# Expert jobs with the order gate, gate, up, down, down, up, and the plain float32 down granule loaded two places later

## The chip, the cores and the metric

The kernel runs on one core of a Trainium2 chip. The metric is the device time of one execution in microseconds. The median of three runs of the kernel before is 1560.11 us (1559.3 to 1567.89).

## The reference

The program is an encoder trunk of two pre-norm residual layers over 256 tokens of width 1024. Each layer mixes tokens (windowed grouped attention on one half, a two-dimensional Fourier transform on the other) and then channels. The channel mixer is a dense SwiGLU in the first layer and, in the second, the top 2 of 8 experts:

```python
def swiglu(h, w_gate, w_up, w_down):
    return (jax.nn.silu(h @ w_gate) * (h @ w_up)) @ w_down

def moe_swiglu(h, w_router, e_gate, e_up, e_down):
    ...
    top_vals, top_idx = lax.top_k(logits, TOP_K)
    top_w = jax.nn.softmax(top_vals, axis=-1)
    gates = jnp.sum(jax.nn.one_hot(top_idx, N_EXPERTS, dtype=jnp.float32) * top_w[..., None], axis=1)
    out = jnp.zeros_like(t)
    for e in range(N_EXPERTS):
        out = out + gates[:, e:e + 1].astype(t.dtype) * swiglu(t, e_gate[e], e_up[e], e_down[e])
```

The hidden width of each SwiGLU is 3584, and all of it is float32. The change touches the experts.

## The kernel before

**Jobs.** The router makes a table of expert jobs; each has at most 128 tokens of one expert, gathered by a matmul with a selection matrix and scattered back likewise. With these inputs there are nine. Every job streams the expert's three weight matrices from HBM in 42 granules of 128 x 2048 float32 (1 MB): per chunk of 512 hidden columns two granules each of gate, up and down (`JF` = 7 chunks).

**Split.** A float32 weight is multiplied as a sum of two parts. ScalarE copies a granule from its raw slot, rounded to `whi` (L956, `split_hi`); VectorE subtracts that from the raw granule and writes the rest to `wlo` (L1257 called from `split_lo`, L1259). Both have `SPL` = 3 slots. TensorE then multiplies both (L496). The semaphore `lo_ready` counts granules that are split, `w_used` those that TensorE has used.

**Two kinds of job.** In a wide job (over 64 tokens) each 128 x 512 block takes three matmuls, and all granules are split (`swiglu`, L706). In a packed job (up to 64 tokens) the high and low part of the tokens lie side by side, so a block takes two matmuls (`packed`, L760); results are folded by a small matmul (`fold_T`, cst,zs in the rows), and the first down granule of a chunk is not split: `down_full` (L791) multiplies it as plain float32 straight from its raw slot (raw,zs in the rows). In each kind the two down granules of chunk j are used one chunk later than its gate and up granules. From the second chunk on, the order of places in a job is gate, gate, down, down, up, up: places 4 and 5 are the gate halves of chunk 1, 6 and 7 the down halves of chunk 0, 8 and 9 the up halves of chunk 1, and so on with a period of 6. Places 40 and 41 are the last down granules.

**Slots.** Places 0 to 5 of a job go to five other tiles that are free by then (`near_raw`; place 5 reuses the first, once that is split). From place 6 on the six slots of `raw` are used in turn: place 6 in slot 0, place 7 in slot 1, and so on. SyncE issues all loads from one queue, in the order of the places (`job_start`, L381, for places 0 to 11, `job_rest`, L401, for the others). Ahead of a load it waits with `slot_free` (L308) until the slot's last granule is split. As the plain granule isn't split, there is `used_raw` (L312) for slot 0: the load waits until TensorE has used it, and all loads behind it wait as well. In a packed job one split counts for two places, so `lo_ready` passes the plain granule with the granule behind it.

**Order of splits.** The engines' programs are written out by hand. In a packed chunk (`packed` on ScalarE, L1155, and on VectorE, L1601) ScalarE copies the up result (`up_copy`, L1166), splits place 7, rounds the activation (`act_hi`), copies the gate result (`gate_copy`, L1161), splits 8, 9, 10, 11 and applies silu. VectorE computes the activation (`act_full`), splits 7, writes the low part (`act_lo`) and splits 8 to 11. The split of place i must not start before TensorE has used place i - 3, whose slot of `whi` it takes.

Of the kernel before, what the change touches and what calls it, by code (L numbers as in the profile page):

```python
# [27 lines left out]
P = 128  # L28
# [12 lines left out]
JF = FF // 512  # L41
# [40 lines left out]
def build_trunk(nc, x, positions, norm_mix, w_in, q_norm, k_norm, sink, w_fmix, g_attn_out,  # L82
                g_fourier_out, w_out, norm_ffn, ffn_gate, ffn_up, ffn_down, w_router,
                e_gate, e_up, e_down, consts, out):
    with ExitStack() as ctx:
# [218 lines left out]
        def _(sp):  # L304
# [71 lines left out]

            def lap_srcs(w, L):
                wg, wu, wd = w
                return [down_gran(wd, L - 1, 0), down_gran(wd, L - 1, 1), up_gran(wu, L, 0), up_gran(wu, L, 1)]

            def job_start(n, w):  # L381
                wg, wu, wd = w
                base = n * JOBG + moe_base
                for i, s in enumerate([up_gran(w_, j, h) for w_, j in ((wg, 0), (wu, 0), (wg, 1)) for h in range(2)]):
                    if isinstance(n, int):
                        if i == 0:
                            sp.wait_ge(h_s, 20)
# [7 lines left out]
                for i, s in enumerate(lap_srcs(w, 1) + [up_gran(wg, 2, 0), up_gran(wg, 2, 1)]):  # L395
                    sp.wait_ge(lo_ready, base - RAW + i + 1)
                    if i == 0 and not isinstance(n, int):
                        sp.wait_ge(w_used, base - RAW + 1)
                    put(i, s)

            def job_rest(n, w):  # L401
                wg, wu, wd = w
                base = n * JOBG + moe_base
                with sp.Fori(0, LAPS - 2) as j:
                    for i, s in enumerate(lap_srcs(w, j + 2) + [up_gran(wg, j + 3, 0), up_gran(wg, j + 3, 1)]):
                        slot_free(base + 2 * RAW + j * 6 + i)
                        if i == 0:
                            used_raw(base + 2 * RAW + j * 6)
                        put(i, s)
                for i, s in enumerate(lap_srcs(w, LAPS) + [down_gran(wd, JF - 1, 0), down_gran(wd, JF - 1, 1)]):  # L410
                    slot_free(base + LAPS * RAW + i)
                    if i == 0:
                        used_raw(base + LAPS * RAW)
                    put(i, s)

            def expert_of(n):
# [77 lines left out]
        def _(pe):  # L494
# [190 lines left out]
            def act_T(f, tiles, step):  # L685

                for t in range(tiles):
                    pe.wait_ge(f.act, step * 2 + (t + 1) * (2 // tiles))
                    for b in range(4):
                        m = nc.tensor.transpose(bank[2 + t][:, b * P:(b + 1) * P], down_rows(actg[:, t, :], b), ident)  # L690
                    m.then_inc(f.T, 2 // tiles)

            def down(f, tiles, step, g, slot, half, first, last):
# [12 lines left out]
            def swiglu(f, tiles, lhi, llo, base, slot0, n7, after_gate0=None, before_last=None, y_free=None,  # L706
# [25 lines left out]
                body(0, True)  # L732
                with pe.Fori(1, JF - 1) as j:
# [26 lines left out]
            def packed(base, lap, n7, after_gate0, before_last, y_free, tokens):  # L760
# [29 lines left out]

                def down_full(j, first):  # L791

                    pe.wait_ge(landed[0], (lap + j + 2) * 16)
                    pe.wait_ge(mo.lo, (n7 + j) * 2 + 1)
                    for b in range(2):
                        for c in range(2):
                            m = mm(bank[4 + c][:], actf[:, b, :], raw[:, 0, (2 * b + c) * 512:(2 * b + c + 1) * 512],
                                   first and b == 0, False)
                    m.then_inc(w_used, 1)

# [31 lines left out]
                body(0, True)  # L832
# [110 lines left out]
        def _(act):  # L943
# [140 lines left out]
            def actT_hi(f, tiles, step):  # L1084
                for t in range(tiles):
                    act.wait_ge(f.T, step * 2 + (t + 1) * (2 // tiles))
                    nc.scalar.activation(actThi[:, t].rearrange("p b s -> p (b s)"), bank[2 + t][:],  # L1087
                                         ACT.Copy).then_inc(f.hi, 2 // tiles)

            def swiglu(f, tiles, base, off0, granule, n7, start=None, before_last=None, done=0):  # L1090
# [64 lines left out]
            def packed(base, granule, n7, start, before_last):  # L1155
# [43 lines left out]
                up_copy(j, base + j * 6 + 4)  # L1199
                sp_(7, j, 2)  # L1200
                act_hi(j, 2)
                gate_copy(j + 1, base + j * 6 + 6)
                sp_(8, j)
                sp_(9, j, granules=base + j * 6 + 6)
                sp_(10, j)
                silu(j + 1)
                up_copy(JF - 1, base + JOBG - 2)
                sp_(11, j)
# [37 lines left out]
        def _(dve):  # L1246
# [211 lines left out]
            def actT_lo(f, tiles, step):  # L1458
                for t in range(tiles):
                    dve.wait_ge(f.hi, step * 2 + (t + 1) * (2 // tiles))  # L1460
                    tt(actTlo[:, t].rearrange("p b s -> p (b s)"), bank[2 + t][:],
                       actThi[:, t].rearrange("p b s -> p (b s)").bitcast(F32), ALU.subtract).then_inc(f.lo, 2 // tiles)

            def swiglu(f, tiles, base, off0, granule, n7, start=None, middle=(), before_last=None, done=0):
# [136 lines left out]
            def packed(base, granule, n7, start, middle, before_last):  # L1601
# [15 lines left out]
                       ALU.subtract).then_inc(mo.lo, 1)  # L1617

                def chunk(j, middle=None):
                    act_full(j)  # L1620
                    sp_(7, j, 2)
                    act_lo(j, 2)
                    sp_(8, j)
                    sp_(9, j)
                    if middle:
                        middle()
# [10 lines left out]
                with dve.Fori(len(middle), JF - 2) as j:  # L1637
                    chunk(j)
                j = JF - 2
                act_full(j)  # L1640
                sp_(7, j, 2)
                act_lo(j, 2)
                for i in (8, 9, 10):
                    sp_(i, j)
                act_full(j + 1)
                act_lo(j + 1, 0)
# [116 lines left out]
```

## Time and profile before

| | before |
|---|---|
| median of 3 runs | 1560.11 us |
| profiled execution | 1559.41 us |
| its span | 1557.5 us |
| TensorE busy | 1486.6 us (95%) |
| VectorE busy | 1141.4 us (73%) |
| ScalarE busy | 969.8 us (62%) |
| HBM read | 464.84 MB, 299 GB/s over the span |
| expert jobs | from about 470 us to the end |

The profiled execution is taken by the hardware profiler; its span is the time between the first and the last instruction. Busy time of TensorE is modelled for the ends of matmuls, so a full share doesn't mean that it runs at its peak. The granted clock was 0.99 of full speed over the span. A timeline row has start, duration, engine, line, operation, output and input, and in brackets the idle time ahead of it with what ended it. Shares over the whole span mix the mixing layers, in which the DMA engines are half idle, with the expert jobs, in which they are nearly full, so the argument is made from windows inside the jobs.

### The profile page before, as it was taken

The page shows a single profiled execution, that of the slowest core. Times are in us where ns is not written, and L with a number is a line of the kernel's source. Part 1 is how long each engine was busy: PE and PEld are TensorE (multiplying, and loading weights), DVE is VectorE, ACT ScalarE, POOL GpSimd, SP SyncE. Part 2 cuts the span into 40 slices and gives each one's busy share as a digit, 9 for nine tenths or more (in the row PEclk, how much of TensorE's full clock was granted, in tenths as well). Part 3 has the DMA queues.
Part 4 walks back from the last instruction along what each step waited for, and adds up shares of the span by engine and source line. Part 5 has one row for each costly group of instructions (what it writes and reads, how often), then busy time and mean ns, then how long its engine had stood idle before and what let it go on. Part 6 is the DMA issues. An engine that isn't in the chain of part 4 may idle for free.

```text
span 1557.5 us, 20108 instructions
## 1 busy us (share of the span) xinstructions
PE 1486.6 (95%) x6756; PEld 1160.1 (74%) x6757; DVE 1141.4 (73%) x926; ACT 969.8 (62%) x888; POOL 11.4 (1%) x24
## 2 busy tenths in 40 slices
PE   7989999999889999999999999999999999999998
PEld 5778888877776676777887887776677888677676
DVE  4665445445757878878887987887887987877877
ACT  4654333444626766776775776677676776777775
POOL 0010000000000000000000000000000000000000
PEclk9999999999979999999999999999999999999999
DMA  9365555551063999998997899799999899799995
GB/s 336 105 120 213 192 188 187 187 166 69 33 262 119 396 400 348 398 399 331 370 374 291 334 374 389 299 398 394 364 401 393 321 369 380 297 397 395 366 396 224
DMA packets 180561, 466.26 MB, mean 299 GB/s; under 512 B 7447, under 2 KB 9623, under 8 KB 162488
## 3 DMA queue, kind: packets, MB, share of 16 engines
q1 hardware_dynamic: 179408, 462.66, 79.1%
q0 software_dynamic: 1120, 3.25, 1.5%
q8 instruction: 16, 0.26, 0.1%
q14 instruction: 9, 0.07, 0.0%
q10 hardware_dynamic: 8, 0.00, 0.0%
HBM read 464.84 MB, written 1.05 MB: 299 GB/s over the span
## 4 chain that ended last, share of the span: by engine, by line
PE 65%; DVE 14%; DMA 7%; issue 7%; ACT 6%; DVEq 0%; SPq 0%; ACTq 0%
PE bank L496 63%; DVE wlo L1257 10%; ACT whi L956 5%; DMA raw<-in_e_down_dram 4%; DMA raw<-in_e_gate_dram 3%; DVE xs L1257 2%; PE bank L690 1%; DVE hT L1257 1%; PE bank L519 1%; DVE probs L1257 0%; DVE probs L1590 0%; ACT hT L994 0%; DVE actT L1257 0%; PE bank L638 0%; ACT probs L1055 0%
## 5 line engine op out<-in xcount | busy, mean ns | idle before, releaser
L1257 DVE TENSOR_TENSOR wlo<-raw,whi 128x2048 fp32r<-128x2048 f32 (+1 forms) x349 | 791.9, 2284 | 216.2 <-ACT whi L956 214.7
L956 ACT ACTIVATE whi<-raw 128x2048 fp32r<-128x2048 f32 x347 | 660.9, 1914 | 276.6 <-PE bank L496 195.1
L496 PE MATMUL bank<-whi,hT 128*128 128x512 f32 (+1 forms) x2112 | 735.3, 399 | 38.6 <-DVE wlo L1257 30.7
L496 PE MATMUL bank<-wlo,hT 128*128 128x512 f32 (+1 forms) x1392 | 543.5, 390 | 0.0
L496 PEld LDWEIGHTS bank<-whi,hT 128*128 128x128 f32 x2112 | 400.0, 190 | 145.4 <-DVE wlo L1257 43.6
L496 PEld LDWEIGHTS bank<-wlo,hT 128*128 128x128 f32 x1392 | 264.8, 190 | 50.9 <-issue 2.1
L496 PE MATMUL bank<-whi,actT 128*128 128x512 f32 x752 | 265.5, 407 | 3.9 <-DVE actT L1257 3.8
L496 PE MATMUL bank<-wlo,actT 128*128 128x512 f32 x472 | 185.5, 393 | 0.0
L496 PEld LDWEIGHTS bank<-whi,actT 128*128 128x128 f32 x752 | 141.2, 188 | 48.9 <-issue 9.9
L496 PE MATMUL bank<-raw,zs 128*128 128x512 f32 x288 | 129.4, 592 | 0.0
L496 PEld LDWEIGHTS bank<-cst,zs 128*128 128x128 f32 x704 | 97.6, 196 | 13.6 <-issue 7.7
L496 PEld LDWEIGHTS bank<-wlo,actT 128*128 128x128 f32 x472 | 88.7, 188 | 23.2 <-issue 5.5
L496 PE MATMUL bank<-cst,zs 128*128 128x64 f32 (+1 forms) x704 | 101.6, 288 | 0.0
L496 PEld LDWEIGHTS bank<-raw,zs 128*128 128x128 f32 x288 | 54.5, 189 | 54.6 <-issue 51.8
L1257 DVE TENSOR_TENSOR wlo<-side,whi 128x2048 fp32r<-128x2048 f32 x18 | 41.2, 2287 | 23.7 <-ACT whi L956 23.7
L1087 ACT ACTIVATE actT<-bank 128x512 fp32r<-128x512 f32 x35 | 20.3, 598 | 58.1 <-PE bank L690 58.1
L1100 ACT ACTIVATE probs<-bank 128x512 f32<-128x512 f32 x35 | 20.2, 598 | 42.8 <-PE bank L496 42.8
L1257 DVE TENSOR_TENSOR wlo<-probsT,whi 128x2048 fp32r<-128x2048 f32 x19 | 43.4, 2283 | 2.7 <-ACT whi L956 2.7
L1257 DVE TENSOR_TENSOR zs<-bank,zs 128x256 f32<-128x256 f32 x42 | 17.8, 424 | 37.1 <-PE bank L496 37.1
L496 PE MATMUL bank<-probs 128*128 128x512 f32 (+2 forms) x86 | 40.3, 610 | 4.6 <-DMA probs<-in_norm_mix_dram 3.2
L496 PE MATMUL bank<-probs,hs 128*128 128x128 f32 x320 | 41.0, 284 | 3.3 <-DVE probs L1583 3.3
L956 ACT ACTIVATE whi<-probsT 128x2048 fp32r<-128x2048 f32 x19 | 36.3, 1912 | 11.6 <-PE bank L496 11.6
(155 smaller groups left out, 792.3 us busy)
## 6 DMA issues: line engine op xcount, KB each, us to landing
raw<-in_e_down_dram SPq DMA_DIRECT2D x126, 1024.0 KB, 7.1
raw<-in_e_up_dram SPq DMA_DIRECT2D x108, 1024.0 KB, 10.0
raw<-in_e_gate_dram SPq DMA_DIRECT2D x90, 1024.0 KB, 10.1
probsT<-in_e_gate_dram SPq DMA_DIRECT2D x18, 1024.0 KB, 6.6
raw<-in_ffn_gate_dram SPq DMA_DIRECT2D x14, 1024.0 KB, 5.0
raw<-in_ffn_up_dram SPq DMA_DIRECT2D x14, 1024.0 KB, 5.0
raw<-in_ffn_down_dram SPq DMA_DIRECT2D x14, 1024.0 KB, 4.8
raw<-in_w_in_dram SPq DMA_DIRECT2D x9, 1024.0 KB, 5.3
```

The lines of the kernel that those rows point to most:

```text
L496: return nc.tensor.matmul(o, a, b, start=start, stop=stop)
L519: m = nc.tensor.transpose(bank[i][:, k * P:(k + 1) * P], hs[:, t, at_:at_ + P], ident)
L690: m = nc.tensor.transpose(bank[2 + t][:, b * P:(b + 1) * P], down_rows(actg[:, t, :], b), ident)
L956: nc.scalar.activation(whi[:, off % SPL, :], src, ACT.Copy).then_inc(hi_ready, count)
L1087: nc.scalar.activation(actThi[:, t].rearrange("p b s -> p (b s)"), bank[2 + t][:], ACT.Copy).then_inc(f.hi, 2 // tiles)
L1100: nc.scalar.activation(actg[:, t, :], bank[t][:], ACT.Silu).then_inc(f.silu, 2 // tiles)
L1257: return nc.vector.tensor_tensor(o, a, b, op)
```

## The change

The order of places in a chunk becomes gate, gate, up, down, down, up, in both kinds of expert job. Places 6, 7, 8 and 9 are then up 0, down 0, down 1, up 1, and the plain granule lies in slot 1. The new `plain_later` lets SyncE issue slots 0, 2, 3, 1, 4, 5 in this order, so that the plain granule's load goes out behind that of up 1, which TensorE uses two places later. The wait for TensorE's use moves from slot 0 to slot 1. TensorE's, ScalarE's and VectorE's programs follow the new order of use; waits are adapted to it. The transposes of a wide job go to bank 3 instead of bank 2, since the up product, which starts in bank 2, now comes ahead of the down products. The dense layer keeps its order.

```diff
             def lap_srcs(w, L):
                 wg, wu, wd = w
-                return [down_gran(wd, L - 1, 0), down_gran(wd, L - 1, 1), up_gran(wu, L, 0), up_gran(wu, L, 1)]
+                return [up_gran(wu, L, 0), down_gran(wd, L - 1, 0), down_gran(wd, L - 1, 1), up_gran(wu, L, 1)]
+
+            def plain_later(lap):
+                return [(i, lap[i]) for i in (0, 2, 3, 1, 4, 5)]
...
-                    for i, s in enumerate(lap_srcs(w, j + 2) + [up_gran(wg, j + 3, 0), up_gran(wg, j + 3, 1)]):
+                    for i, s in plain_later(lap_srcs(w, j + 2) + [up_gran(wg, j + 3, 0), up_gran(wg, j + 3, 1)]):
                         slot_free(base + 2 * RAW + j * 6 + i)
-                        if i == 0:
-                            used_raw(base + 2 * RAW + j * 6)
+                        if i == 1:
+                            used_raw(base + 2 * RAW + j * 6 + 1)
                         put(i, s)
...
-                        m = nc.tensor.transpose(bank[2 + t][:, b * P:(b + 1) * P], down_rows(actg[:, t, :], b), ident)
+                        m = nc.tensor.transpose(bank[4 - tiles + t][:, b * P:(b + 1) * P], down_rows(actg[:, t, :], b), ident)
...
+                    at_ = 2 if f is dn else 3
+                    if f is mo:
+                        pe_up(b + 2, 6, 0)
                     if first and y_free:
                         y_free()
-                    down(f, tiles, n7 + j, b + 2, s(6), 0, first, False)
-                    down(f, tiles, n7 + j, b + 3, s(7), 1, False, False)
-                    pe_up(b + 4, 8, 0)
+                    down(f, tiles, n7 + j, b + at_, s(4 + at_), 0, first, False)
+                    down(f, tiles, n7 + j, b + at_ + 1, s(5 + at_), 1, False, False)
+                    if f is dn:
+                        pe_up(b + 4, 8, 0)
                     pe_up(b + 5, 9, 1)
...
-                    pe.wait_ge(landed[0], (lap + j + 2) * 16)
+                    pe.wait_ge(landed[1], (lap + j + 2) * 16)
...
                     proj(g + 1, 5, 1, 0)
+                    proj(g + 2, 6, 0, 2)
                     if first:
                         y_free()
                     down_full(j, first)
-                    down_split(j, g + 3, 7, 1, False)
-                    proj(g + 4, 8, 0, 2)
+                    down_split(j, g + 4, 8, 1, False)
                     gate_T(j + 1)
                     proj(g + 5, 9, 1, 2)
...
                     up_copy(j, base + j * 6 + 4)
-                    sp_(7, j, 2)
+                    sp_(6, j)
+                    sp_(8, j, 2)
+                    gate_copy(j + 1, base + j * 6 + 6)
                     act_hi(j, 2)
-                    gate_copy(j + 1, base + j * 6 + 6)
-                    sp_(8, j)
-                    sp_(9, j, granules=base + j * 6 + 6)
-                    sp_(10, j)
+                    sp_(9, j)
+                    sp_(10, j, granules=base + j * 6 + 5)
                     sp_(11, j)
...
                 def chunk(j, middle=None):
+                    sp_(6, j)
                     act_full(j)
-                    sp_(7, j, 2)
+                    sp_(8, j, 2)
                     act_lo(j, 2)
-                    sp_(8, j)
                     sp_(9, j)
```

## Rows read from the trace of the kernel before

**Rows 1.** The page's head: span, and busy time by engine (share of the span, instructions).

```profile
span 1557.5 us, 20108 instructions
PE 1486.6 (95%) x6756; PEld 1160.1 (74%) x6757; DVE 1141.4 (73%) x926; ACT 969.8 (62%) x888; POOL 11.4 (1%) x24
```

**Rows 2.** Windows: a packed chunk and a stretch of a wide job.

```profile
core 0: us, PE busy (x) PEld busy (x) DVE busy (x) ACT busy (x) POOL busy (x), PEclk, DMA share, GB/s
540.20:556.00 15.80, 15.09 (x65) 10.69 (x64) 12.06 (x8) 10.99 (x10) 0.00 (x0) 1.00 1.04 398
754.00:773.00 19.00, 19.00 (x86) 15.78 (x85) 16.89 (x10) 14.16 (x9) 0.00 (x0) 1.00 0.98 370
```

**Rows 3.** Timeline, ScalarE: splits that waited for a landing, first packed job.

```profile
515.92 1.92 ACT L956 ACTIVATE whi<-raw 128x2048 fp32r<-128x2048 f32 x1 [0.75 <-DMA raw<-in_e_gate_dram]
...
560.67 1.92 ACT L956 ACTIVATE whi<-raw 128x2048 fp32r<-128x2048 f32 x1 [0.93 <-DMA raw<-in_e_gate_dram]
563.36 1.92 ACT L956 ACTIVATE whi<-raw 128x2048 fp32r<-128x2048 f32 x1 [0.78 <-DMA raw<-in_e_gate_dram]
568.36 1.92 ACT L956 ACTIVATE whi<-raw 128x2048 fp32r<-128x2048 f32 x1 [2.33 <-DMA raw<-in_e_down_dram]
...
576.19 1.92 ACT L956 ACTIVATE whi<-raw 128x2048 fp32r<-128x2048 f32 x1 [0.65 <-DMA raw<-in_e_down_dram]
```

**Rows 4.** Timeline, SyncE's queue: loads issued in the first three jobs.

```profile
496.19 1.03 SPq L319 DMA_DIRECT2D raw<-in_e_down_dram  x2
...
590.07 0.37 SPq L319 DMA_DIRECT2D probsT<-in_e_gate_dram  x1
...
611.82 1.02 SPq L319 DMA_DIRECT2D raw<-in_e_down_dram  x2
...
704.24 0.37 SPq L319 DMA_DIRECT2D probsT<-in_e_gate_dram  x1
```

**Rows 5.** Timeline, ScalarE: up copy and first ring split, second job.

```profile
602.62 0.58 ACT L1169 ACTIVATE zs<-bank 128x512 f32<-128x512 f32 x1
604.77 1.91 ACT L956 ACTIVATE whi<-raw 128x2048 fp32r<-128x2048 f32 x1 [1.57 <-PE bank L496]
```

**Rows 6.** Timeline, VectorE: split of place 5, second job.

```profile
603.62 2.28 DVE L1257 TENSOR_TENSOR wlo<-probsT,whi 128x2048 fp32r<-128x2048 f32 x1
```

**Rows 7.** Timeline, TensorE: second gate granule, plain granule and the fold, second job.

```profile
605.95 0.50 PE L496 MATMUL bank<-whi,hT 128*128 128x512 f32 x1 [0.39 <-DVE wlo L1257]
...
607.90 3.59 PE L496 MATMUL bank<-raw,zs 128*128 128x512 f32 x8
...
615.01 1.04 PE L496 MATMUL bank<-cst,zs 128*128 128x64 f32 x8
```

**Rows 8.** DMA issues near 590.1, 611.8, 621.0: size, us to landing.

```profile
probsT<-in_e_gate_dram SPq DMA_DIRECT2D x1, 1024.0 KB, 5.8
...
raw<-in_e_down_dram SPq DMA_DIRECT2D x1, 1024.0 KB, 4.8
...
raw<-in_e_gate_dram SPq DMA_DIRECT2D x1, 1024.0 KB, 9.1
```

**Rows 9.** Timeline, TensorE: last full chunk of the first packed job.

```profile
564.96 0.50 PE L496 MATMUL bank<-whi,hT 128*128 128x512 f32 x1 [0.52 <-DVE wlo L1257]
...
569.69 3.59 PE L496 MATMUL bank<-raw,zs 128*128 128x512 f32 x8
...
577.19 1.04 PE L496 MATMUL bank<-cst,zs 128*128 128x64 f32 x8
...
579.97 1.95 PE L496 MATMUL bank<-probs,hs 128*128 128x128 f32 x16
```

**Rows 10.** Timelines of a wide chunk: SyncE's queue, ScalarE, VectorE, TensorE.

```profile
765.25 2.54 SPq L319 DMA_DIRECT2D raw<-in_e_up_dram  x2
...
775.14 1.91 ACT L956 ACTIVATE whi<-raw 128x2048 fp32r<-128x2048 f32 x1
...
777.08 2.29 DVE L1257 TENSOR_TENSOR wlo<-raw,whi 128x2048 fp32r<-128x2048 f32 x1 [0.92 <-ACT whi L956]
...
777.19 0.40 PE L496 MATMUL bank<-whi,actT 128*128 128x512 f32 x1
...
782.69 0.39 PE L496 MATMUL bank<-whi,hT 128*128 128x512 f32 x1
```

More of the change, by code:

```diff
@@ L394, in job_start @@
                     load(near_raw[i % NSLOT], s, near_landed[i % NSLOT])
-                for i, s in enumerate(lap_srcs(w, 1) + [up_gran(wg, 2, 0), up_gran(wg, 2, 1)]):
+                for i, s in plain_later(lap_srcs(w, 1) + [up_gran(wg, 2, 0), up_gran(wg, 2, 1)]):
                     sp.wait_ge(lo_ready, base - RAW + i + 1)
-                    if i == 0 and not isinstance(n, int):
-                        sp.wait_ge(w_used, base - RAW + 1)
+                    if i == 1 and not isinstance(n, int):
+                        sp.wait_ge(w_used, base - RAW + 2)
                     put(i, s)
@@ L404, in job_rest @@
                 with sp.Fori(0, LAPS - 2) as j:
-                    for i, s in enumerate(lap_srcs(w, j + 2) + [up_gran(wg, j + 3, 0), up_gran(wg, j + 3, 1)]):
+                    for i, s in plain_later(lap_srcs(w, j + 2) + [up_gran(wg, j + 3, 0), up_gran(wg, j + 3, 1)]):
                         slot_free(base + 2 * RAW + j * 6 + i)
-                        if i == 0:
-                            used_raw(base + 2 * RAW + j * 6)
+                        if i == 1:
+                            used_raw(base + 2 * RAW + j * 6 + 1)
                         put(i, s)
-                for i, s in enumerate(lap_srcs(w, LAPS) + [down_gran(wd, JF - 1, 0), down_gran(wd, JF - 1, 1)]):
+                for i, s in plain_later(lap_srcs(w, LAPS) + [down_gran(wd, JF - 1, 0), down_gran(wd, JF - 1, 1)]):
                     slot_free(base + LAPS * RAW + i)
-                    if i == 0:
-                        used_raw(base + LAPS * RAW)
+                    if i == 1:
+                        used_raw(base + LAPS * RAW + 1)
                     put(i, s)
@@ L796, in down_full @@
                         for c in range(2):
-                            m = mm(bank[4 + c][:], actf[:, b, :], raw[:, 0, (2 * b + c) * 512:(2 * b + c + 1) * 512],
+                            m = mm(bank[4 + c][:], actf[:, b, :], raw[:, 1, (2 * b + c) * 512:(2 * b + c + 1) * 512],
                                    first and b == 0, False)
@@ L1086, in actT_hi @@
                     act.wait_ge(f.T, step * 2 + (t + 1) * (2 // tiles))
-                    nc.scalar.activation(actThi[:, t].rearrange("p b s -> p (b s)"), bank[2 + t][:],
+                    nc.scalar.activation(actThi[:, t].rearrange("p b s -> p (b s)"), bank[4 - tiles + t][:],
                                          ACT.Copy).then_inc(f.hi, 2 // tiles)
@@ L1199, in packed @@
                 up_copy(j, base + j * 6 + 4)
-                sp_(7, j, 2)
+                sp_(6, j)
+                sp_(8, j, 2)
+                gate_copy(j + 1, base + j * 6 + 6)
                 act_hi(j, 2)
-                gate_copy(j + 1, base + j * 6 + 6)
-                sp_(8, j)
-                sp_(9, j, granules=base + j * 6 + 6)
-                sp_(10, j)
+                sp_(9, j)
+                sp_(10, j, granules=base + j * 6 + 5)
                 silu(j + 1)
@@ L1460, in actT_lo @@
                     dve.wait_ge(f.hi, step * 2 + (t + 1) * (2 // tiles))
-                    tt(actTlo[:, t].rearrange("p b s -> p (b s)"), bank[2 + t][:],
+                    tt(actTlo[:, t].rearrange("p b s -> p (b s)"), bank[4 - tiles + t][:],
                        actThi[:, t].rearrange("p b s -> p (b s)").bitcast(F32), ALU.subtract).then_inc(f.lo, 2 // tiles)
@@ L1619, in chunk @@
                 def chunk(j, middle=None):
+                    sp_(6, j)
                     act_full(j)
-                    sp_(7, j, 2)
+                    sp_(8, j, 2)
                     act_lo(j, 2)
-                    sp_(8, j)
                     sp_(9, j)
@@ L1639, in packed @@
                 j = JF - 2
+                sp_(6, j)
                 act_full(j)
-                sp_(7, j, 2)
+                sp_(8, j, 2)
                 act_lo(j, 2)
-                for i in (8, 9, 10):
+                for i in (9, 10):
                     sp_(i, j)
```

## The prediction

> **What bounds the kernel now.** The page gives a span of 1557.5 us with TensorE busy for 95% of it [rows 1]. That share hides which resource paces each job, so I read the windows next. In the packed kind of expert job one 15.8 us window, one chunk of six granules, moves 398 GB/s with a DMA share of 1.04, while TensorE is busy for 15.09 us. In the wide kind a 19 us window moves 370 GB/s and TensorE has no gap [rows 2]. A granule is 128 x 2048 x 4 bytes, 1.049 MB, so six at 398 GB/s take 15.8 us: a packed chunk is as long as its transfers. The trace has six packed jobs and three wide ones, in the order P P W W P P W P P.
>
> Then I read, in a packed job, what ScalarE's split waits for: from the middle of the job on it is a landing [rows 3]. The gate halves start 2.69 us apart (560.67, 563.36), and 5.0 us later the second of the two down granules: about 2.7 us for a gate or up granule and 2.5 for a down one.
>
> At the start of every job it is otherwise. All slots are full, and the queue holds its next load until the plain down granule of the first chunk is used. In the second job it resumes at 611.82 [rows 4]. So three things must be priced: this resumption, the end of a packed job, and the slack of a wide one.
>
> **The start of a packed job.** I follow the second job and name granules by their place. Places 6 to 9 were down 0 (plain), down 1, up 0, up 1 and become up 0, down 0 (plain), down 1, up 1.
> - Slot 0 is then free when up 0 has been split. Its ScalarE half can begin when the up values are copied, 602.62 + 0.58 = 603.2 [rows 5], instead of 604.77, since it needs the buffer freed one place earlier. VectorE ends its split of place 5 at 603.62 + 2.28 = 605.9 [rows 6]; one more of 2.2 us gives 608.1, and the load is issued at 608.3 instead of 611.82: 3.5 us earlier.
> - Slot 2 follows when place 8 has been split. That split starts after the second gate granule, on which TensorE works from 605.95 to 607.9 [rows 7], hence at 608.1, takes 1.9 us on ScalarE and 2.3 on VectorE (as in [rows 10]), and lets the load go at 612.6. A down granule landed 4.8 us after its issue on an idle queue [rows 8], so this one lands at 617.4.
> - Slot 3 needs place 9. Its split waits for TensorE's up 0 (608.1 to 610.0) and two small ScalarE copies, so it runs 610.9 to 612.8 on ScalarE and to 615.3 on VectorE; issue 615.5. It lands 2.7 us after 617.4, or 5.8 us after its issue, which is what a nearly idle queue gave a gate granule [rows 8]: 620.1 to 621.3.
> - The plain granule is issued right behind it. Its wait is over: TensorE has used the old one by about 613.4. It lands at 622.6 to 623.8, and the two gate granules 5.4 us later, at 628.0 to 629.2.
> - Before, the second of them was issued at 620.95 and landed 9.1 us later, at 630.05 [rows 8]. The transfers are thus ahead by 0.9 to 2.0 us from here on; I take 1.5, the middle. The 3.5 us don't survive, because the next two loads still depend on splits which come no earlier.
>
> In the first job the second gate granule's split had to wait for its landing until 515.9 [rows 3]. Its resumption, 496.19, lies 115.6 us ahead of the second job's [rows 4]; moved back by that, the new landings are 512.4 to 513.6, so the gain is 2.3 to 3.5 us, and I take 2.9. The four other packed jobs are taken as the second. Sum of the starts: 5 x 1.5 + 2.9 = 10.4 us.
>
> **The middle.** Nothing is won where transfers set the pace. TensorE's own chunk is 15.0 us from 564.96 to 579.97 [rows 9], gaps included, under 15.8. All loads of the new order come at least 5 us ahead of their turn, so the queue stays full. Whether alternating the 2 KB rows of up granules with the 8 KB rows of down ones changes the rate isn't in the trace. Before, they alternate once per lap, after the change twice; I take nothing, and 0.1 us either way in each of some 30 laps, 3 us, for the range.
>
> **The end of a packed job.** Here the price is paid. Let L be the landing of place 40, the first of the last two down granules, 576.1 [rows 3]. Before, TensorE runs without a DMA wait from the gate granule at 564.96 and starts the next job's gather at 579.97, L + 3.9 [rows 9]. After, the plain granule of the last full chunk lands just ahead of place 40, at L - 2.45. Behind it TensorE still has the plain granule, down 1, the fold and up 1. The plain granule and the split one behind it take 5.2 us: the 7.1 us from 607.90 to the fold at 615.01 hold these two and the up granule, of 1.9 us like the gate granule ahead of them [rows 7]. Fold and up 1 take 2.8 us (577.19 to 579.97) [rows 9]. With 0.1 us from landing to start that is L - 2.35 + 5.2 + 2.8 = L + 5.65: 1.75 us later. Everything to the next job's first split hangs on this chain (fold, gather, the last two down granules, the split of near granule 0), and SP's next load waits for that split: it was issued at 590.07, L + 13.9 [rows 4]. It lies at the end of the transfers in flight, so its delay is not covered: 6 x 1.75 = 10.5 us.
>
> Together the packed jobs give -10.4 + 10.5 = +0.1 us.
>
> **The wide jobs.** TensorE is the bound, so the earlier release of slot 0 brings nothing. What can cost is the later load of slot 1, which here is an ordinary split granule. In the lap of 765 us the load of slot 2 goes out at 765.25, that of slot 3 about 2.2 us later, and slot 1's would follow 0.6 later, at 768.0 [rows 10]. From the landings [rows 8]: slot 2 lands at 765.25 + 4.8 = 770.05, slot 3 at 772.8 to 773.2, slot 1 at 775.2 to 775.7. Its split starts at 775.14 today and VectorE is through at 777.08 + 2.29 = 779.37, while TensorE comes to it at 777.19 + 2.75 = 779.94 (two granules take the 5.50 us to 782.69) [rows 10]. So 0.57 us are to spare and a landing up to about 775.7 costs nothing: it just fits. I take 0 for it, and for the range up to 0.5 us in each of 5 laps of 3 jobs, 7.5 us. The new bank of the transposes and the earlier up granule add no instruction.
>
> In the Trainium skill, "DMA: Bandwidth & Descriptors", section "Rules for kernel authors", the advice is to issue a DMA early and wait for it late; the edit issues one granule later, against that. The same page's section "Anatomy of one DMA" puts a fixed 2.0 us on each transfer besides its bytes at 436 GB/s; an estimate from it is 4.4 us for this granule, where the trace has 4.8, and it would put the wide landing 0.4 us earlier, inside the spare time.
>
> **The sum** against the profiled execution's own 1559.41 us: +0.1 + 0 = 1559.5. That execution lies 0.7 us under the median of 1560.11, so I state 1560.
>
> **Rivals.**
> - Faster, 1549.6: the starts gain their 10.4 us and the ends don't pay, because TensorE's chain behind the last plain granule overlaps the transfers more than I think (for example if the near granules are still in flight when the next load is issued). For it: 590.07 lies within about 2 us of the point where the transfers run out. Against it: the gather waits for exactly this chain. If transfers were not the bound in the middle either, three laps per job could gain 0.4 us each, 7 us, which ends at 1552.
> - Slower, 1567 to 1575: the wide jobs starve at slot 1. The mechanism is the landing after 775.7 in the table above; 0.5 us late gives 15 x 0.5 = 7.5 us, 1.0 us late gives 15. It decides from 0.57 us. For it: my landing touches the limit. Against: on a queue with gaps landings were as short as 4.8 us. A packed job that pays at its end and gains nothing at its start ends at 1570 too.
> - The edit doesn't do what it says: SP still stops behind a use of TensorE before the queue has run dry, and the first load of a job goes out no earlier. Then the time is 1559 to 1562, within no change.
>
> **Chances.** Wash as computed, or no effect: 0.60, with its own range 1555 to 1565. Faster rival: 0.22. Slower rival: 0.18. For the range of 8 in 10 I take 1549 to 1569: the low end is the faster rival, the high end the slower one with a little over 0.5 us. The bound of 0.5% (7.8 us), about what a measurement of this kernel can tell from no change, gives faster 0.22, same 0.60, slower 0.18.
>
> **What would show it.** In the second job SP's first load of the loop starts 3.5 us nearer to the job's start. The second gate granule's landing is 1.5 us nearer. TensorE's plain group in the last full chunk waits for a down landing, by 2 us, and the gather of the next job starts 5.65 us, not 3.9, after the landing of place 40. Wide chunks stay at 17.15 us, and their splits show no DMA wait above 0.6 us. I am wrong if packed jobs get shorter than 113 us each (from the load at 590.07 to its like in the next job, 704.24, it is 114.2 today [rows 4]), or if a wide chunk lengthens.

## The result, and the profile after

| | before | after |
|---|---|---|
| median | 1559.61 us (20 runs) | 1568.13 us (20 runs) |
| lowest to highest | 1556.6 to 1568.23 | 1563.15 to 1576.8 |
| ratio, 95% interval | | 1.0050 [1.0036, 1.0063] |
| profiled execution | 1559.41 us | 1565.69 us |
| its span | 1557.5 us | 1563.8 us |

The change makes the kernel 0.5% slower, 8.5 us, inside the range of 1549 to 1569 but not the case that I took as the likeliest. Executions of every kernel, of the one before too, fall in two groups some 8 us apart, by the clock granted to TensorE ahead of the expert jobs and in the first of them, so I compare the lengths of jobs inside the profiled executions, and medians of those executions whose mean granted clock was 0.991 or more.

The page's head answers to [rows 1]. TensorE is busy for 5.4 us more and the span is 6.3 us longer; no share moves by a point.

```profile
span 1563.8 us, 20102 instructions
PE 1492.0 (95%) x6756; PEld 1158.2 (74%) x6757; DVE 1136.2 (73%) x926; ACT 964.0 (62%) x888; POOL 11.5 (1%) x24
```

So I cut the time at the jobs. A job begins where ScalarE makes the second of its two copies of the gathered tokens (hT<-bank). These are that copy at the end of the fourth job before (first fence) and after (second fence); the fourth job began at 827.45 before and 827.75 after.

```profile
957.10 0.63 ACT L1148 ACTIVATE hT<-bank 128x512 fp32r<-128x512 f32 x1 [1.13 <-PE bank L496]
```

```profile
961.73 0.63 ACT L1155 ACTIVATE hT<-bank 128x512 fp32r<-128x512 f32 x1 [1.13 <-PE bank L499]
```

957.10 - 827.45 = 129.65 us became 961.73 - 827.75 = 133.98 us. All nine, in their order (the ninth ends the span and is 13.0 and 12.9 us beyond its listed end):

| | P | P | W | W | P | P | W | P | P | all |
|---|---|---|---|---|---|---|---|---|---|---|
| before | 115.70 | 114.18 | 128.59 | 129.65 | 115.08 | 114.20 | 128.60 | 115.12 | 114.42 | 1075.54 |
| after | 113.90 | 114.76 | 129.90 | 133.98 | 115.11 | 114.57 | 129.40 | 115.30 | 114.76 | 1081.68 |
| difference | -1.80 | +0.58 | +1.31 | +4.33 | +0.03 | +0.37 | +0.80 | +0.18 | +0.34 | +6.14 |

The three wide jobs give +6.4 us, five packed ones +1.5 and the first -1.8. That is 6.1 of the 6.3 us. The time went into the wide jobs, whose splits waited for nothing that mattered before.

**A wide chunk after.** The chunks of a wide job are counted from one copy of the transposed activation (L1094) to the next: 17.15 us each before, and 16.77 for the sixth and last. In the fourth job after they are 17.16, 17.92, 18.17, 17.88 and 18.68 us, and 17.07 for the last; in the third 17.15 to 17.59, in the seventh 17.16 to 17.59. The third chunk of the fourth job shows how. First SyncE's queue, with the loads of slots 2, 3 and 1 in this order, beside 765.25 in [rows 10]:

```profile
878.78 0.35 SPq L319 DMA_DIRECT2D raw<-in_e_down_dram  x1
880.88 0.37 SPq L319 DMA_DIRECT2D raw<-in_e_up_dram  x1
881.62 0.34 SPq L319 DMA_DIRECT2D raw<-in_e_down_dram  x1
```

and from the DMA view, the time from issue to landing of each of the three:

```profile
raw<-in_e_down_dram SPq DMA_DIRECT2D x1, 1024.0 KB, 5.0
...
raw<-in_e_up_dram SPq DMA_DIRECT2D x1, 1024.0 KB, 6.6
...
raw<-in_e_down_dram SPq DMA_DIRECT2D x1, 1024.0 KB, 8.4
```

They land at 883.8, 887.5 and 890.0. Then ScalarE's timeline: the activation copy ahead of the split of 775.14 in [rows 10] (first fence), and after, the activation copy, the split of slot 1 and the next activation copy (second fence):

```profile
774.65 0.60 ACT L1087 ACTIVATE actT<-bank 128x512 fp32r<-128x512 f32 x1 [1.41 <-PE bank L690]
```

```profile
888.21 0.60 ACT L1094 ACTIVATE actT<-bank 128x512 fp32r<-128x512 f32 x1 [1.41 <-PE bank L693]
890.14 1.92 ACT L963 ACTIVATE whi<-raw 128x2048 fp32r<-128x2048 f32 x1 [1.33 <-DMA raw<-in_e_down_dram]
...
906.38 0.60 ACT L1094 ACTIVATE actT<-bank 128x512 fp32r<-128x512 f32 x1 [1.41 <-PE bank L693]
```

VectorE follows, and TensorE behind it:

```profile
892.09 4.58 DVE L1264 TENSOR_TENSOR wlo<-raw,whi 128x2048 fp32r<-128x2048 f32 x2 [2.19 <-ACT whi L963]
```

```profile
894.43 0.50 PE L499 MATMUL bank<-whi,actT 128*128 128x512 f32 x1 [0.73 <-DVE wlo L1264]
```

The reader should see one chain. On time the split starts 775.14 - 774.65 = 0.49 us after the copy. Here it starts 890.14 - 888.21 = 1.93 us after it, when the granule is there: 1.44 us late, of which ScalarE's row shows 1.33 as idle time. VectorE's first granule is done at 892.09 + 2.29 = 894.38. TensorE has idled for 0.73 us and starts at 894.43. The chunk takes 906.38 - 888.21 = 18.17 us, 1.02 longer than before. So 1.44 - 1.02 = 0.42 us of the lateness were covered, and the rest was paid. The same reading holds in the 13 laps of this execution that grew by more than 0.05 us: each grew by the lateness of its split less 0.42 to 0.45 us. (A lap is one turn through the six slots; a wide job has five of them from place 12 on.) In the waits view over the span, the landing of a down granule holds up ScalarE 21 times, 16.5 us in all (sum, times, longest):

```profile
ACT whi L963 <- DMA raw<-in_e_down_dram: 16.5, 21, 1.9
ACT whi L963 <- DMA raw<-in_e_gate_dram: 5.5, 7, 1.1
PE bank L499 <- DMA raw<-in_e_down_dram: 4.3, 10, 0.6
```

The same view for the stretch of the third and fourth job (698 to 957 us), and for that of the seventh (1192 to 1320 us):

```profile
ACT whi L963 <- DMA raw<-in_e_down_dram: 8.9, 10, 1.9
...
ACT whi L963 <- DMA raw<-in_e_down_dram: 2.4, 5, 0.8
```

These are 15 waits, one in each of five laps of three jobs, 11.3 us in all. As a row shows 0.11 us less than the lateness, each wait costs what it has above some 0.32 us: 11.3 - 15 x 0.32 = 6.5 us, which is the 6.4 us of the table. Before, the same stretches have no wait of ScalarE for a down granule.

**A packed job after.** In the second job, SyncE's loads, which answer to [rows 4]:

```profile
588.47 0.37 SPq L319 DMA_DIRECT2D probsT<-in_e_gate_dram  x1
...
606.77 0.38 SPq L319 DMA_DIRECT2D raw<-in_e_up_dram  x1
611.13 0.34 SPq L319 DMA_DIRECT2D raw<-in_e_down_dram  x1
613.44 0.37 SPq L319 DMA_DIRECT2D raw<-in_e_up_dram  x1
614.17 0.35 SPq L319 DMA_DIRECT2D raw<-in_e_down_dram  x1
616.96 2.51 SPq L319 DMA_DIRECT2D raw<-in_e_gate_dram  x2
```

The first load of the loop goes out 18.30 us after the job's first load, where it was 611.82 - 590.07 = 21.75: 3.45 us earlier. The second gate granule is issued at 619.1, and the DMA view has its landing:

```profile
raw<-in_e_gate_dram SPq DMA_DIRECT2D x1, 1024.0 KB, 8.0
```

That is 627.1, 38.6 us after 588.47; before, it was 40.0 (630.05 - 590.07). At the end of this job stand ScalarE's split of place 40 and TensorE's plain group and gather, first before, then after:

```profile
690.36 1.92 ACT L956 ACTIVATE whi<-raw 128x2048 fp32r<-128x2048 f32 x1 [0.63 <-DMA raw<-in_e_down_dram]
...
694.14 1.95 PE L496 MATMUL bank<-probs,hs 128*128 128x128 f32 x16
```

```profile
687.46 1.91 ACT L963 ACTIVATE whi<-raw 128x2048 fp32r<-128x2048 f32 x1 [0.85 <-DMA raw<-in_e_down_dram]
...
684.99 3.69 PE L499 MATMUL bank<-raw,zs 128*128 128x512 f32 x8 [0.48 <-DMA raw<-in_e_down_dram]
...
693.13 1.95 PE L499 MATMUL bank<-probs,hs 128*128 128x128 f32 x16
```

With L taken 0.08 us ahead of the split, the gather comes at 694.14 - 690.28 = L + 3.9 before and 693.13 - 687.38 = L + 5.75 after. From the job's first load to L it takes 100.2 us before and 98.9 after, and to the gather 104.1 and 104.7: the gain of the start is lost at the end.

### The profile page after: what moved, and what is told of

It is laid out like the page before. It is cut to its first block, busy times and chain, and to the rows that moved or that the text cites. A ratio compares the mean times of both kernels' runs of the same rounds, so it can differ in the third digit from the quotient of the medians.

```text
span 1563.8 us, 20102 instructions
## 1 busy us (share of the span) xinstructions
PE 1492.0 (95%) x6756; PEld 1158.2 (74%) x6757; DVE 1136.2 (73%) x926; ACT 964.0 (62%) x888; POOL 11.5 (1%) x24
## 4 chain that ended last, share of the span: by engine, by line
PE 64%; DVE 13%; issue 8%; DMA 7%; ACT 7%; SPq 0%; DVEq 0%; ACTq 0%
PE bank L499 63%; DVE wlo L1264 9%; DMA raw<-in_e_down_dram 7%; ACT whi L963 5%; DVE xs L1264 1%; PE bank L693 1%; DVE hT L1264 1%; DMA raw<-in_w_in_dram 1%; DVE actT L1264 0%; DVE probs L1264 0%; PE bank L522 0%; SPq L319 0%; ACT hT L1001 0%; PE bank L641 0%; ACT probs L1062 0%
## 5 line engine op out<-in xcount | busy, mean ns | idle before, releaser
L499 PEld LDWEIGHTS bank<-whi,hT 128*128 128x128 f32 x2112 | 399.7, 190 | 139.7 <-DVE wlo L1264 38.6
L499 PE MATMUL bank<-whi,actT 128*128 128x512 f32 x752 | 270.4, 414 | 7.3 <-DVE actT L1264 3.8
L1094 ACT ACTIVATE actT<-bank 128x512 fp32r<-128x512 f32 x35 | 20.3, 598 | 58.1 <-PE bank L693 58.1
L499 PEld LDWEIGHTS bank<-probs,hs 128*128 128x128 f32 x320 | 40.6, 203 | 4.1 <-DVE probs L1590 3.4
L1176 ACT ACTIVATE zs<-bank 128x512 f32<-128x512 f32 x42 | 25.1, 598 | 29.0 <-PE bank L499 29.0
```

The source lines that it names most:

```text
L499: return nc.tensor.matmul(o, a, b, start=start, stop=stop)
L1176: nc.scalar.activation(ucopy, bank[2][:], ACT.Copy).then_inc(mo.act, 2)
```

## The experiments

My theory after the result: both kinds of job do what is priced above, and only the late load of slot 1 in wide jobs costs time. Rivals: the new order of use (with the other bank of the transposes) slows the wide jobs by itself; or packed jobs carry the loss in a way that one profile hides. Here is what the jobs of every profiled execution took, three wide ones and the packed ones but for the first. The first is left out because the clock ahead of it moves it: it took 118.1 to 118.6 us in e1, e2 and e7 and 116.45 in e8, whose executions had the lower clock there, and 113.9 to 116.2 in the others. The last column is the median of the executions with a mean granted clock of 0.991 or more, and their number; for the kernel before it covers three sets of runs beside the experiments.

| kernel | load order of slots, wide / packed | 3 W, us | 5 P, us | ratio of times to before | at the higher clock, us |
|---|---|---|---|---|---|
| before | in order, old order of use | 386.84 | 573.0 | | 1558.5 to 1559.0 (53) |
| after | 0 2 3 1 4 5 | 393.28 | 574.5 | 1.0050 [1.0036, 1.0063] | 1566.8 (11) |
| after_again | the same | 395.84 | 573.78 | 1.0056 [1.0031, 1.0082] | 1568.3 (6) |
| e1_in_order | in order | 386.9 | 572.81 | 1.0011 [0.9988, 1.0034] | 1558.4 (4) |
| e2_wide_in_order | in order / 0 2 3 1 4 5 | 386.9 | 573.58 | 1.0003 [0.9983, 1.0022] | 1560.3 (7) |
| e3_packed_in_order | 0 2 3 1 4 5 / in order | 392.01 | 572.72 | 1.0023 [1.0002, 1.0045] | 1562.5 (6) |
| e4_three_later | 0 2 3 4 1 5 | 444.63 | 594.1 | 1.0491 [1.0466, 1.0516] | none |
| e5_one_later | 0 2 1 3 4 5 | 386.89 | 569.82 | 0.9978 [0.9955, 1.0001] | 1555.2 (8) |
| e5_again | the same | 386.89 | 570.99 | 0.9989 [0.9971, 1.0007] | 1555.5 (8) |
| e6_one_later_packed | in order / 0 2 1 3 4 5 | 386.9 | 570.46 | 0.9972 [0.9951, 0.9993] | 1555.0 (9) |
| e7_load_only | 1 2 0 3 4 5, old order of use | 400.85 | 578.55 | 1.0118 [1.0082, 1.0154] | 1577.2 (2) |
| e8_first_lap | in order / see below | 386.86 | 569.2 | 0.9974 [0.9958, 0.9990] | 1553.3 (5) |

**The order of use alone (e1_in_order).**

```diff
             def plain_later(lap):
-                return [(i, lap[i]) for i in (0, 2, 3, 1, 4, 5)]
+                return [(i, lap[i]) for i in (0, 1, 2, 3, 4, 5)]
```

> The new order of use, but all slots loaded in the order of their places, 0 to 5, in every job. Theory (the late load of slot 1 starves the wide jobs, and in packed jobs it costs at the end what it gives at the start): wide jobs go back to about 129.6 us (chunks of 17.16 us, no split waits for a down landing), 6.4 us less than the changed kernel's profile over the three; in packed jobs the gather of the next job starts about 4.2 us after the landing of place 40 instead of 5.8, and of the 1.4 us that the start gained about 1.1 stay, so each is 1.3 us shorter. Time about 1554, 14 us under the changed kernel and 5 under the one before. Rival A (the new order of use or the new bank slows wide jobs): they keep chunks of over 17.3 us, time 1561. Rival B (only the start of packed jobs matters, and the in-order wait brings the old start back): packed jobs longer than before the change by 0 to 1 us, time 1560.

The wide jobs are back at 386.9 us, so the new order of use and the bank cost them nothing; that rival has fallen. The packed jobs are 1.7 us shorter in all than after, 0.3 each where 1.3 was expected, so the expected time of 1554 wasn't reached either. The second job's rows (first load, split of place 40, gather) say why:

```profile
598.42 0.37 SPq L319 DMA_DIRECT2D probsT<-in_e_gate_dram  x1
...
698.23 1.92 ACT L963 ACTIVATE whi<-raw 128x2048 fp32r<-128x2048 f32 x1 [0.57 <-DMA raw<-in_e_down_dram]
...
702.44 1.95 PE L499 MATMUL bank<-probs,hs 128*128 128x128 f32 x16
```

The end is paid back (698.15 + 4.3), but first load to L takes 99.7 us, between before (100.2) and after (98.9): the order of use alone keeps only 0.5 of the start's 1.3 us. The median, 1566.45 us, looks like after's because eight of its twelve executions had a mean granted clock of 0.986 or 0.987; the other four, at 0.991, have the 1558.4 of the table. Windows of one stretch ahead of the jobs, whose code is the same, show it in the profiled executions, before and then this kernel (after the length, busy time by engine, then granted clock, DMA share, GB/s):

```profile
395.00:415.00 20.00, 16.97 (x126) 15.17 (x124) 16.73 (x26) 16.30 (x44) 0.00 (x0) 1.00 0.00 1
```

```profile
395.00:415.00 20.00, 17.96 (x84) 15.13 (x85) 12.86 (x19) 12.26 (x29) 0.00 (x0) 0.73 0.00 0
```

1.00 is the level of 2.4 GHz; 0.73 is a stretch with part of it at 1.2 GHz. TensorE has records for 17 to 18 of 20 us in both. The jobs begin at 468.98 us before and 474.92 here, and the first job takes 115.70 and 118.11 us: these are the 8 us.

**Late only in one kind of job (e2_wide_in_order, e3_packed_in_order).** SyncE reads the kind of the job and takes the order from it, for the five laps from place 12 on; e3 swaps the two tuples. Places 6 to 11, which are loaded ahead of this branch, keep the order 0 2 3 1 4 5 in every job of both kernels.

```diff
-            def job_rest(n, w):
+            def laps(n, w, places):
...
+            def job_rest(n, w):
+                wide = read_wide(sp, n)
+                with sp.If(wide == 1):
+                    laps(n, w, (0, 1, 2, 3, 4, 5))
+                with sp.Else():
+                    laps(n, w, (0, 2, 3, 1, 4, 5))
```

> SyncE reads a job's kind and loads the laps of a wide job in order; packed jobs keep the late load of slot 1. Theory: wide chunks back to 17.16 us, packed jobs as in the changed kernel: 6.4 us less than the changed kernel's profile, about 1559 to 1562. Rival A (order of use or bank): wide chunks stay long, no change from the changed kernel, 1566 to 1568.

> The mirror image: laps of packed jobs are loaded in order, wide jobs keep the late load of slot 1. Theory: wide jobs as long as in the changed kernel (131 to 132 us each), packed jobs 1.3 us shorter each: 8 us less than the changed kernel, about 1560. Rival B (the late load helps packed jobs): they get longer, and the time is at or over the changed kernel's 1568.

Late in packed jobs alone, the kernel is as fast as before (1.0003) with its wide jobs at 386.9 us, so the late load in places 6 to 11 costs a wide job nothing. Late in wide jobs alone, these take 392.0 us, +5.2, and packed ones stay as in e1. So most of the loss lies in the wide jobs and comes from the late load. The medians, 1561.26 and 1565.60 us, have ratios whose intervals overlap; at the higher clock e2 has 1558.9 to 1561.5 us and e3 1561.2 to 1564.5. There e2 stands 1.9 us above e1, with seven and four executions, so late in packed jobs seems to cost a little as well.

**After once more (after_again).**

> The changed kernel once more, beside the others on one chip. Nine times of the job starts in its profile: wide jobs longer than before by 6 us over the three (1.3, 4.3 and 0.8 in its first profile), packed jobs by 0.1 to 0.6 us each. 1567 in runs whose TensorE clock wasn't lowered just ahead of the jobs.

It measures 1569.29 us, ratio 1.0056. Its wide jobs take 395.84 us, +9.0, in another spread: 131.29, 132.67 and 131.88 us instead of 129.90, 133.98 and 129.40. Here 14 laps waited, and those that grew by more than 0.05 us again did so by the lateness of their split less 0.42 to 0.45 us. The wide cost is thus 6.4 to 9.0 us, and which job pays how much changes between executions. Its packed jobs take 573.78 us, +0.8, and the first one 115.68, as before.

**One place further (e4_three_later).**

```diff
-                return [(i, lap[i]) for i in (0, 2, 3, 1, 4, 5)]
+                return [(i, lap[i]) for i in (0, 2, 3, 4, 1, 5)]
```

> The suspected cause taken further: slot 1 is loaded three places later, behind slot 4, in every job. Theory: in wide jobs the landing that misses by up to 1.5 us now misses by 2.7 us more (one gate granule), in each of 15 laps, so 40 us more; in packed jobs the plain granule lands behind place 40, so the ends come 2.5 us later, 15 us over six. Time about 1615 to 1625. Rival A (order of use or bank): no more than a few us over the changed kernel.

The time is 1639.98 us, above what I expected. Wide jobs take 57.8 us more than before, 3.9 in each of 15 laps, and the packed ones 21 us. ScalarE's splits of slot 1 in two successive wide chunks, and the waits view:

```profile
901.06 1.91 ACT L963 ACTIVATE whi<-raw 128x2048 fp32r<-128x2048 f32 x1 [3.49 <-DMA raw<-in_e_down_dram]
...
922.08 1.91 ACT L963 ACTIVATE whi<-raw 128x2048 fp32r<-128x2048 f32 x1 [2.76 <-DMA raw<-in_e_down_dram]
```

```profile
ACT whi L963 <- DMA raw<-in_e_down_dram: 44.6, 15, 3.8
...
PE bank L499 <- DMA raw<-in_e_down_dram: 18.2, 28, 1.8
```

Fifteen waits of ScalarE, 3.0 us on the mean and 3.8 at most. In the wide jobs the cost over the place of the load is 0 (one place), 0.4 to 0.6 us per lap (two) and 3.9 (three): a threshold and then a steep climb, as of a landing against a deadline. I had taken the wide jobs at about +40 us, and the waits give that: 44.6 - 15 x 0.32 = 39.8 us. The other 18 come with the granted clock. It was 1.00 in the late wide chunks of the kernels before and after; here it was in four of the 15 only, and these last 19.50 to 19.62 us, which is 17.15 and their lateness less 0.43 to 0.44 us. The other eleven had 0.85 to 0.92 and last 20.48 to 23.28 us. Two successive chunks of the fourth job, from copy to copy (lengths, busy time by engine, granted clock, DMA share, GB/s):

```profile
896.97:918.72 21.75, 18.87 (x78) 15.23 (x77) 16.23 (x15) 12.35 (x9) 0.00 (x0) 0.92 0.81 304
918.72:938.30 19.58, 17.43 (x78) 14.18 (x77) 14.75 (x9) 12.36 (x9) 0.00 (x0) 1.00 0.84 317
```

In the first, TensorE idled for 2.88 us before the late granule and the clock was lower behind the gap; in the second it idled for 2.15 us and the clock stayed.

**One place less (e5_one_later, e5_again).**

```diff
-                return [(i, lap[i]) for i in (0, 2, 3, 1, 4, 5)]
+                return [(i, lap[i]) for i in (0, 2, 1, 3, 4, 5)]
```

> The new order of use with slot 1 loaded one place later, ahead of slot 3 instead of behind it: 0, 2, 1, 3, 4, 5. Theory: in wide jobs slot 1 is issued at the split of place 8 and lands about 5 us earlier than in the changed kernel, ahead of its use: wide chunks of 17.16 us, 386.9 us for the three jobs. In packed jobs the plain granule lands 2.7 us earlier, so that TensorE reaches it later than it lands: the gather starts about 4.3 us after the landing of place 40 (as with all slots in order) instead of 5.75, while the start keeps the changed kernel's 98.9 us from the near load to that landing. Packed jobs 113.2 us, 1.0 less than before the change. Time 1553 to 1555. Rival B (start and end are tied, what the one gains the other gives back): packed jobs 114.1 to 114.6 us, time 1558 to 1560.

> One place later in every job once more, beside the first-lap kernel: wide jobs 386.9 us, five packed jobs 569.8 us, 1555.

The medians are 1555.67 and 1556.18 us. The wide jobs are at 386.89 us: in a chunk of the fourth job, the split of slot 1 follows the activation copy by 0.49 us without a wait, and the next copy comes 17.16 us later.

```profile
868.96 0.60 ACT L1094 ACTIVATE actT<-bank 128x512 fp32r<-128x512 f32 x1 [1.42 <-PE bank L693]
869.45 1.91 ACT L963 ACTIVATE whi<-raw 128x2048 fp32r<-128x2048 f32 x1
...
886.12 0.60 ACT L1094 ACTIVATE actT<-bank 128x512 fp32r<-128x512 f32 x1 [1.41 <-PE bank L693]
```

The packed jobs are 3.2 and 2.0 us shorter in all than before, 0.4 to 0.6 each; I had expected 1.0. In the second job L comes 99.8 us after the first load, and the gather at L + 4.1:

```profile
589.12 0.37 SPq L319 DMA_DIRECT2D probsT<-in_e_gate_dram  x1
...
689.04 1.92 ACT L963 ACTIVATE whi<-raw 128x2048 fp32r<-128x2048 f32 x1 [0.59 <-DMA raw<-in_e_down_dram]
...
693.10 1.95 PE L499 MATMUL bank<-probs,hs 128*128 128x128 f32 x16
```

**One place later in packed jobs only (e6_one_later_packed).** The wide jobs load in order from place 12 on, with the edit of e2; places 6 to 11 are loaded one place late in every job.

> As the one-later kernel, but wide jobs load their laps in order. Theory: equal to the one-later kernel in both kinds of job within 0.3 us each, as one place is no longer late in a wide job. If wide jobs are shorter here than there, one place is still too late.

The median is 1555.10 us. Its jobs are those of e5, which shows again that one place later costs a wide job nothing.

**The late load without the new order of use (e7_load_only).** This is the kernel before, with its three loops of loads put into the new order (one of them is shown):

```diff
+            def plain_later(lap):
+                return [(i, lap[i]) for i in (1, 2, 0, 3, 4, 5)]
...
-                    for i, s in enumerate(lap_srcs(w, j + 2) + [up_gran(wg, j + 3, 0), up_gran(wg, j + 3, 1)]):
+                    for i, s in plain_later(lap_srcs(w, j + 2) + [up_gran(wg, j + 3, 0), up_gran(wg, j + 3, 1)]):
```

> The other half of the change alone: the old order of use with the plain granule's slot, here slot 0, loaded two places later (1, 2, 0, 3, 4, 5). Theory: in wide jobs slot 0 lands 2.7 us after ScalarE would split it, against 0.6 to be spared, so chunks of 18 to 19 us, 22 us more over 15 laps; packed jobs within 1.5 us of before. Time 1578 to 1590. Rival A (order of use or bank slows the wide jobs, not the load): wide jobs 386.9 us as before.

It takes 1580.37 us, ratio 1.0118. The wide jobs pay 14.0 us (I had expected 22), the packed ones 5.5 in all. ScalarE waits 2.55 and 3.52 us in two successive wide chunks (0.88 us of each is idle time that this split has before too, behind TensorE):

```profile
881.59 1.92 ACT L959 ACTIVATE whi<-raw 128x2048 fp32r<-128x2048 f32 x1 [2.55 <-DMA raw<-in_e_down_dram]
...
900.61 1.91 ACT L959 ACTIVATE whi<-raw 128x2048 fp32r<-128x2048 f32 x1 [3.52 <-DMA raw<-in_e_down_dram]
```

So the late load hurts in the old order of use as well, and more: 14.0 against 6.4 to 9.0 us. The new order of use lowers the price of the late load; it doesn't cause the loss. Why it lowers it isn't settled, as the granule is loaded two places late in both.

**Late only where a packed job starts (e8_first_lap).** The start wants the plain granule late, the end wants it early. Here the packed jobs load two places late in places 12 to 17 and one place late from then on; the wide ones load in order from place 12. Places 6 to 11 keep the two places late in every job.

```diff
+                lap(0, (0, 2, 3, 1, 4, 5))
+                with sp.Fori(1, LAPS - 2) as j:
+                    lap(j, (0, 2, 1, 3, 4, 5))
```

> Packed jobs load slot 1 two places later in the first lap of the loop only (places 12 to 17) and one place later afterwards; wide jobs load in order. Theory (the start gains through the first lap, the end pays through the last, and the two are separate): from the near load to the landing of place 40 98.9 us in the second job, as in the changed kernel, and the gather 4.1 to 4.3 us after it, as with one place later: packed jobs about 113.2 to 113.5 us, up to 0.5 shorter than with one place later throughout, time 1553 to 1554.5. Rival B (what the start gains the end gives back): packed jobs 113.7 to 114.1 us, time 1555 to 1557.

The median is 1556.99 us. The five packed jobs take 569.2 us, the shortest of all, but 113.8 each is in the range that I had given to the rival, and so is the median. At the higher clock its five executions have 1553.3 us (1552.3 to 1553.6), inside the range of the theory and 2.2 under those of e5_again beside it. In the second job L is 98.3 us after the first load, so the start's gain stays whole; but the gather comes at L + 5.1:

```profile
593.26 0.37 SPq L319 DMA_DIRECT2D probsT<-in_e_gate_dram  x1
...
691.65 1.92 ACT L974 ACTIVATE whi<-raw 128x2048 fp32r<-128x2048 f32 x1 [0.57 <-DMA raw<-in_e_down_dram]
...
686.67 0.50 PE L510 MATMUL bank<-whi,hT 128*128 128x512 f32 x1 [0.29 <-DVE wlo L1275]
...
696.68 1.95 PE L510 MATMUL bank<-probs,hs 128*128 128x128 f32 x16
```

From 686.67 on TensorE waits for no DMA: the last 10 us are its own work. With the transfers this far ahead it has become the bound at the end of the job.

## Why the prediction was wrong, step by step

- **Packed job, start: right.** The first load of the loop came 3.45 us earlier (3.5 predicted), the second gate granule landed 1.4 us earlier (1.5).
- **Packed job, middle: right as far as shown.** From that landing (38.6 us after the first load, 40.0 before) to L the jobs need 60.3 and 60.2 us, so the new alternation of granules changed nothing here.
- **Packed job, end: right in what it costs.** Gather at L + 5.75 (L + 5.65 predicted). One of its signs missed: TensorE's plain group waited 0.48 us for its landing, where I had 2, because TensorE's work ahead of it ended later than I had thought.
- **Packed jobs, sum: right.** I had +0.25 us for each of the five and -1.15 for the first, +0.1 in all. Measured: +1.5 and -1.8 in one profile, +0.8 and 0.0 in the other, -0.3 and +0.8 in all. The term of the first job isn't tested by this: the same kernel has it at 113.90 and at 115.68 us.
- **Wide job, deadline: nearly right.** 0.57 us to spare predicted; covered were 0.42 us in the chain above and 0.41 to 0.45 in all 34 laps of after, after_again and e3 that grew by more than 0.05 us. The issue was right too: slot 1 goes out 2.84 us after slot 2 (2.75 predicted).
- **Wide job, landing of slot 1: this step failed.** I let slot 3 land at 772.8 to 773.2, which is 5.4 to 5.8 us after its issue, and slot 1 2.45 behind, 7.2 to 7.7 us after its own. In the chunk above slot 3 landed 6.6 us after its issue and 3.7 behind slot 2, and slot 1 8.4 after its own. The estimate leaned on a 5.8 of a queue at the start of a job [rows 8]; in this chunk the up granule came 0.8 us later than that. In the first four laps of every wide job of after and after_again, 24 in all, slot 2 landed 4.7 to 5.0 us after its issue (4.8 predicted) and slot 1 2.4 to 2.5 behind slot 3 (2.45 predicted), but slot 3 landed 5.4 to 7.1 us after its issue. So only the up granule between the two was mis-sized, and "it just fits" became 1.44 us late against 0.42 to spare. I took 0 for the term; it is 6.4 to 9.0 us, about 0.5 per lap, the figure that I had kept for the range alone.
- **The slower rival came**, with its mechanism and its price: 1567 for 0.5 us a lap, 1568.13 measured. Its chance of 0.18 was too small. A term that ends on its own limit, with an unseen landing in it, should have had about as much chance as the spare side, and its cost could only be a loss.

The Trainium skill, "DMA: Bandwidth & Descriptors", section "Rules for kernel authors", advises to issue a DMA early and to wait for it late. In the wide jobs the trace bears it out: the load issued two places later turned into a wait of ScalarE in each of the 15 laps. In the packed jobs e5 shows the other side: with the load one place later, five of them were 2.0 to 3.2 us shorter in all than before, and 1.8 to 3.0 shorter than with the new order of use alone. The estimate of 4.4 us by the Trainium skill, same page, section "Anatomy of one DMA", stands against 5.0 and 6.6 us in the chunk above; the fit of that section is for transfers that GpSimd issues, and these go out from SyncE.

**Open.** That an up granule behind one down granule lands 5.4 to 7.1 us after its issue was read from the traces, and why it does was not tested; a granule's row length, its place in memory or the gap in the queue may each be the cause. Where e5's packed jobs win is open as well: its second job has the same 104.0 us from first load to gather as e1's, and the gain lies in later ones. The fourth job paid 4.3 of 6.4 us in one execution because its up granules took 6.2 to 7.1 us to land, against 5.5 to 6.0 in the third and seventh; why they differ between jobs and executions is open too.

## What to carry to other kernels

A load order that several kinds of job share has to be priced in the kind with the least slack: here the place of one load was worth nothing or a small gain in transfer-bound jobs and 0.5 us a lap in TensorE-bound ones. Where the term for a deadline comes out at its limit, treat it as a coin with a loss on one side, and try the smaller step first: one place later instead of two took 1555.7 us, and one place later in packed jobs alone 1555.1 us (0.9972 [0.9951, 0.9993] of before), which beats both kernels. A miss of a deadline costs its lateness less the spare time as long as the clock holds; in e4 the gaps brought the clock down, and the loss was 57.8 us where that sum gives 39.8. When loads at the start of a job are brought forward, the same edit must not lengthen the work behind the job's last landing, or the gain is given back there.

## What was unexpected of the hardware

A 1 MB up granule (rows of 2 KB) issued 2.10 us behind a down granule (rows of 8 KB) landed 3.7 us behind it, though its bytes in a full queue take 2.7 us; in 24 laps of one kernel this distance was 2.8 to 4.3 us. In the same code ahead of the jobs the granted clock of two profiled executions was 1.00 and 0.73 in the window 395 to 415 us, with TensorE busy for 17 to 18 of 20 us in both, and executions that differ so in their mean clock lie some 8 us apart. And in e4 the clock of a wide chunk was lower behind an idle gap of 2.88 us, and not behind one of 2.15.
